# Reading 24 modulation tiles during the attentions instead of during the second block's first projection

### What does this kernel compute?

```python
def reference(x, ...):
    x = first_block(x, ...)          # two _layer calls
    return second_block(x, c_2, ...)

def _layer(x, ...):
    h = _rms_norm(x, g_pre)
    proj = jnp.einsum('bsd,de->bse', h, w_in)
    ...                              # three attentions: grouped, latent, neighbourhood
    y = jnp.einsum('bse,ed->bsd', jnp.concatenate([o_a, o_b, o_c], axis=-1), w_out)
    return x + _rms_norm(y, g_post)

def second_block(x, c, w_ada, b_ada, ...):
    c_act = jax.nn.silu(c)
    mod = (c_act @ w_ada[l] + b_ada[l]).reshape(B, 6, 1, D)
    shift1, scale1, gate1, shift2, scale2, gate2 = jnp.moveaxis(mod, 1, 0)
    h = rmsnorm(x, g_norm_mix[l]) * (1.0 + scale1) + shift1
    ... = split_cols(h @ w_in[l], IN_SIZES)
    o_nsa = nsa_attention(...)       # compressed, selected and window branches
    o_ret = retention(...)
    x = x + gate1 * (jnp.concatenate([o_nsa, o_ret], axis=-1) @ w_out[l])
    h2 = rmsnorm(x, g_norm_ffn[l]) * (1.0 + scale2) + shift2
    x = x + gate2 * peer_ffn(h2, ...)
```

### What was edited?

The 24 tiles leave the loop of TM2. Each of the two attentions of the first block takes eight: two after `maxima(1)`, two after `normalise(0)`, two after `normalise(3)`, two after `normalise(4)`. The second block's sparse attention takes the last eight: three after the zero-padded key copy, three after the compressed values, two after the compressed probabilities. GpSimd issues the loads in the same order; in the first block the first two are issued ahead of the neighbourhood bias and the other six behind it. The number of tiles, their size and the work on each are the same. The tiles are taken in order of the matrix, so the cuts at which the sums are finished move too, and the second cut is finished later.

```diff
--- before.py
+++ after.py
@@ -77,15 +77,15 @@
 ADA_UNIT = DM // 2
 ADA_UNITS = MODS * KD * 2
 
-ADA_TM, ADA_FM, ADA_WO = 20, 20, 16
-ADA_LAYER = ADA_TM + ADA_FM + ADA_WO
-ADA_TM2, ADA_FM2, ADA_WO2 = 24, 40, 16
-A_TM2 = LAYERS * ADA_LAYER
-A_FM2 = A_TM2 + ADA_TM2
-A_WO2 = A_FM2 + ADA_FM2
+ADA_TM, ADA_FM, ADA_ATT, ADA_WO = 20, 20, 8, 16
+ADA_LAYER = ADA_TM + ADA_FM + ADA_ATT + ADA_WO
+ADA_FM2, ADA_NSA, ADA_WO2 = 40, 8, 16
+A_FM2 = LAYERS * ADA_LAYER
+A_NSA = A_FM2 + ADA_FM2
+A_WO2 = A_NSA + ADA_NSA
 assert A_WO2 + ADA_WO2 == ADA_UNITS
 
-MOD_CUTS = (0, A_TM2 // 2, A_WO2 // 2, ADA_UNITS // 2)
+MOD_CUTS = (0, A_FM2 // 2, A_WO2 // 2, ADA_UNITS // 2)
 
 
 A_Q, A_K, A_V, B_CQ, C_V, B_CKV, B_KR, TM_W = 0, 1024, 1280, 1536, 2048, 2560, 2816, 3072
@@ -1315,6 +1315,8 @@
                 rsqrt([(msq[:, 0:20], ssq[:, 0:20], HD), (msq[:, 20:22], ssq[:, 20:22], 512),
                        (msq[:, 22:24], ssq[:, 22:24], 256)], msq, rsq, qrs_done)
                 modulation(l * (ADA_LAYER // 2) + ADA_TM // 2, ADA_FM)
+                l_att = l * (ADA_LAYER // 2) + (ADA_TM + ADA_FM) // 2
+                modulation(l_att, 2)
 
                 pool.wait_ge(unit_done, l * (LAYER_G * R) + (TM_G + FM_G) * R)
                 pool.sem_inc(pool_passed, 1)
@@ -1323,10 +1325,11 @@
                 pool.wait_ge(c1_ready, 16)
                 nb8 = nbias.rearrange("p a b c -> p (a b) c")
                 pl.tensor_tensor(nb8, nb8, c1("nbr")[:, None, :].to_broadcast([P, 8, SEQ]), ALU.add).then_inc(bias_masked, 1)
+                modulation(l_att + 1, ADA_ATT - 2)
                 pool.wait_ge(o_done, ROUNDS * (l + 1))
                 pool.sem_inc(pool_passed, 1)
                 pool.dma_start(gpost, g_post[l]).then_inc(gpost_ready, 16)
-                modulation(l * (ADA_LAYER // 2) + (ADA_TM + ADA_FM) // 2, ADA_WO)
+                modulation(l_att + ADA_ATT // 2, ADA_WO)
 
                 pool.wait_ge(tm_free, l * TM_N + (TM_N + 2))
                 pool.sem_inc(pool_passed, 1)
@@ -1337,7 +1340,7 @@
             pool.dma_start(area(C2, CONST2_W), const2).then_inc(c2_ready, 16)
             pl.memset(kcz, 0.0).then_inc(zeroed, 1)
             rstd_of(LAYERS, sq_done, prs_done)
-            modulation(A_TM2 // 2, ADA_TM2 + ADA_FM2)
+            modulation(A_FM2 // 2, ADA_FM2)
             pool.wait_ge(unit_done, G_CMP * R)
             for w in range(2):
                 pl.memset(cmp_in[w], 0.0).then_inc(zeroed, 1)
@@ -1345,6 +1348,7 @@
             for i in range(2):
                 pool.dma_start(decay3[i].rearrange("p a b -> p (a b)"),
                                decays[:, i * (DECAY_W // 2):(i + 1) * (DECAY_W // 2)]).then_inc(decay_ready[i], 16)
+            modulation(A_NSA // 2, ADA_NSA)
             pool.wait_ge(nss_done, 1)
             rsqrt([(hs, hs, NSA_D)], hs, cw, nrs_done)
             pool.wait_ge(nss_done, 2)
@@ -1592,8 +1596,11 @@
                     p4 = prob[buf].rearrange("p h t k -> p (h t) k")
                     tt(p4, p4, rinv[:, buf, 0:4].unsqueeze(2).to_broadcast([P, 4, SEQ]), ALU.mult).then_inc(p_ready, 1)
 
+                l_att = l_ada + (ADA_TM + ADA_FM) // 2
                 maxima(0)
                 maxima(1)
+                modulation(l_att, 0)
+                modulation(l_att, 1)
                 gl = l * LAYER_G + TM_G + FM_G
                 dve.wait_ge(unit_done, gl * R + 2)
                 for t in range(T):
@@ -1607,6 +1614,8 @@
                 dve.wait_ge(kpe_full, l + 1)
                 v.tensor_copy(kpT[0:64, :], ps[0:64, 7, 0:SEQ]).then_inc(kpe_done, 1)
                 normalise(0)
+                modulation(l_att, 2)
+                modulation(l_att, 3)
                 dve.wait_ge(qpt_full, l + 1)
                 v.tensor_copy(qpT[0:64].rearrange("p a b -> p (a b)"), ps[0:64, 4:6, :].rearrange("p a b -> p (a b)")).then_inc(qpt_done, 1)
                 dve.wait_ge(unit_done, gl * R + R)
@@ -1617,6 +1626,9 @@
                         normalise(j + 1)
                     else:
                         low(gl + LAT_G, 0).then_inc(lo_done, 1)
+                    if j in (2, 3):
+                        modulation(l_att, 2 * j)
+                        modulation(l_att, 2 * j + 1)
                     if j < ROUNDS - 2:
                         maxima(j + 2)
                     dve.wait_ge(pv_full, ROUNDS * l + (j + 1))
@@ -1633,7 +1645,7 @@
 
                 for j in range(WO_G * R):
                     next_low(g0 + j // R, j % R)
-                    modulation(l_ada + (ADA_TM + ADA_FM) // 2, j)
+                    modulation(l_att + ADA_ATT // 2, j)
                     i, c = j // R, j % R
                     if i and c == R - 2:
                         if i == 1:
@@ -1672,8 +1684,6 @@
             with dve.Fori(0, TM2_G) as i:
                 for c in range(R):
                     next_low(i + G_TM2, c)
-                    for h in (2 * c, 2 * c + 1):
-                        modulation(i * R + A_TM2 // 2, h)
 
             def column_slots(i, begins=False, ends=False):
                 for j in range(2 * R):
@@ -1702,14 +1712,14 @@
                             last = tt(cmp_in[w][rows, half * 2 + gp, 16 * a:16 * a + 16, :], src,
                                       pe_cols[rows, w, 16 * a:16 * a + 16].unsqueeze(2).to_broadcast([64, 16, NCMP]), ALU.add)
                 last.then_inc(cin_done, 1)
-                if w == 0:
-                    take_modulation(1)
             dve.wait_ge(zeroed, 4)
             for br, chunk in ((0, KS), (1, KW)):
                 for half in range(2):
                     rows = slice(half * 64, half * 64 + 64)
                     last = v.tensor_copy(kz[rows, br, half * 2:half * 2 + 2, :], PF2[rows, chunk:chunk + 2, :])
             last.then_inc(kz_done, 1)
+            for j in range(3):
+                modulation(A_NSA // 2, j)
             dve.wait_ge(kc_full, 1)
             for half in range(2):
                 rows = slice(half * 64, half * 64 + 64)
@@ -1720,6 +1730,8 @@
             dve.sem_inc(lo_done, R)
             v.tensor_copy(vcmp[0:NCMP].rearrange("p a b -> p (a b)"), ps[0:NCMP, 6, 0:4 * NSA_D]).then_inc(vc_done, 1)
 
+            for j in range(3, 6):
+                modulation(A_NSA // 2, j)
             dve.wait_ge(cs_full, 1)
             cp = cprob.rearrange("p a b -> p (a b)")
             st(stt(cp, ps[:, 7, 0:T * NSA_HEADS * NCMP], NSA_D ** -0.5, c2("cmp_bias"), ALU.mult, ALU.add))
@@ -1740,6 +1752,9 @@
             dve.wait_ge(ct_full, 1)
             v.tensor_copy(cprobT[0:NCMP, 16:32, :].rearrange("p a b -> p (a b)"),
                           ps[0:NCMP, 4:8, :].rearrange("p a b -> p (a b)")).then_inc(ct_done, 1)
+            for j in range(6, ADA_NSA):
+                modulation(A_NSA // 2, j)
+            take_modulation(1)
             dve.wait_ge(cpv_full, 1)
             st.done()
             tt(onsa, ps[:, 0:4, :].rearrange("p b (j d) -> p (b j) d", d=NSA_D),
```

### Where does the old version spend its time?

The page is one execution under the profiler, slowest core; times in us unless marked ns, Lnnn a source line. Parts: engine busy times, 40 slices in busy tenths (PEclk is TensorE's granted clock), DMA queues, the critical chain, the costliest instruction groups (busy, mean ns, idle before and its releaser), DMA issues. The chain is left out here.

```text
span 3232.7 us, 45992 instructions
## 1 busy us (share of the span) xinstructions
PE 3048.0 (94%) x17110; PEld 2612.0 (81%) x17110; DVE 2215.1 (69%) x2748; ACT 1273.4 (39%) x1461; POOL 153.6 (5%) x246
## 2 busy tenths in 40 slices
PE   6999899999898999889998999999999999999997
PEld 5888688887777888888888988888888878877785
DVE  4586666675676665566569678745885478899744
ACT  4343444443443332334433334443344443444343
POOL 0011010101011001010000000000000000000000
PEclk9999999999999999899999999999999999999998
DMA  7866367664568775007444444455445544445453
GB/s 276 275 219 230 150 248 262 247 250 170 205 231 279 275 281 226 5 27 270 173 143 156 169 147 178 169 195 182 156 175 178 193 169 170 176 161 180 169 191 123
DMA packets 99163, 620.55 MB, mean 192 GB/s; under 512 B 10992, under 2 KB 11120, under 8 KB 36208
## 3 DMA queue, kind: packets, MB, share of 16 engines
q1 hardware_dynamic: 70112, 509.88, 44.2%
q0 software_dynamic: 28944, 109.25, 9.1%
HBM read 616.99 MB, written 2.10 MB: 192 GB/s over the span
## 5 line engine op out<-in xcount | busy, mean ns | idle before, releaser
L1416 DVE TENSOR_TENSOR wl<-ring,wh 128x2048 fp32r<-128x2048 f32 x468 | 1066.4, 2279 | 672.8 <-ACT wh L907 398.1
L907 ACT ACTIVATE wh<-ring 128x2048 fp32r<-128x2048 f32 x468 | 894.9, 1912 | 1377.4 <-PE ps L491 688.3
L489 PE MATMUL ps<-hhl,wh 128*128 128x512 f32 x3200 | 1154.1, 404 | 23.2 <-DVE wl L1416 19.4
L491 PE MATMUL ps<-hhl,wl 128*128 128x256 f32 x3200 | 902.8, 282 | 0.0
L489 PEld LDWEIGHTS ps<-hhl,wh 128*128 128x128 f32 x3200 | 607.2, 190 | 172.8 <-DVE wl L1416 21.6
L491 PEld LDWEIGHTS ps<-hhl,wl 128*128 128x128 f32 x3200 | 611.1, 191 | 0.0
L476 PE MATMUL ps<-wh,hhl 128*128 128x512 f32 (+1 forms) x864 | 336.1, 389 | 16.9 <-DVE wl L1416 12.1
L477 PE MATMUL ps<-wl,hhl 128*128 128x512 f32 (+1 forms) x864 | 333.4, 386 | 0.0
L478 PE MATMUL ps<-wh,hhl 128*128 128x512 f32 (+1 forms) x864 | 333.0, 385 | 0.0
L1432 DVE SCALAR_TENSOR_TENSOR aring<-aring,BIG 128x1024 f32<-128x1024 f32 x192 | 234.2, 1221 | 40.4 <-DMA aring<-in_ada 39.0
L822 PE MATMUL ps<-wh,stage_h 128*128 128x512 f32 x768 | 205.7, 390 | 4.1 <-issue 2.0
(11 more groups left out here) (252 smaller groups left out, 3240.0 us busy)
## 6 DMA issues: line engine op xcount, KB each, us to landing
ring<-in_stream SPq DMA_DIRECT2D x480, 1024.0 KB, 4.8
aring<-in_ada POOLq DMA_DIRECT2D x192, 512.0 KB, 4.8
X<-in_x SPq DMA_DIRECT2D x1, 2048.0 KB, 12.0
BIG<-in_nbr_bias POOLq DMA_DIRECT2D x2, 1024.0 KB, 5.1
BIG<-in_g_post POOLq DMA_DIRECT2D x2, 1024.0 KB, 7.2
out<-X SPq DMA_DIRECT2D x2, 1024.0 KB, 4.0
BIG<-in_decays POOLq DMA_DIRECT2D x2, 768.0 KB, 5.4
BIG<-in_cond SPq DMA_DIRECT2D x1, 1024.0 KB, 14.0
```

Source lines behind the costliest of these rows:

```text
L489: mm(ps[:, 4 + c, :], wh[:, c % 2, w], hhl[:, k, :, :].rearrange("p a b -> p (a b)"), start=(k == 0), stop=False, skip_group_check=True)
L491: last = mm(ps[:, 4 + c, 0:SEQ], wl[:, c % 2, w], hh[:, k, :], start=False, stop=(k == KD - 1), skip_group_check=True)
L907: return nc.scalar.activation(o, i, func, **kw)
L1416: return tt(blocks(wl[:, c % 2, :], cols), blocks(ring[:, c, :], cols), blocks(wh[:, c % 2, :].bitcast(F32), cols), ALU.subtract)
```

### What were the times without the change?

| | us |
|---|---|
| median of 3 runs (3232.79 to 3238.96) | 3233.33 |
| profiled execution, its own time | 3234.34 |
| its span in the profile | 3232.7 |
| TensorE busy | 3048.0 (94%) |
| VectorE busy | 2215.1 (69%) |
| ScalarE busy | 1273.4 (39%) |
| GpSimd busy | 153.6 (5%) |
| all 192 modulation tiles on VectorE | 234.2, 1221 ns each |

### What was predicted before the run?

The prediction took DMA bandwidth, through VectorE's queue order, to bound the second block's first projection. It set 13.5 us saved against about 1.5 paid, net 12 us, giving 3221 us, range 3217 to 3228.

### Faster or slower?

The kernel needs nearly the same time, 0.38% less.

The changed kernel takes 3223.05 us (median of 12 runs, 3213.54 to 3229.07) against 3235.51 us before (12 runs, 3231.47 to 3240.18): a ratio of 0.9962, 95% interval 0.9952 to 0.9973, which is 12 us less, with 9 to 16 us in the interval. The profiled executions differ by 14.6 us (spans 3218.1 and 3232.7); they are single ones, so that difference is read by stretch and not as a whole.

The account below looks back on a forecast made before the run.

Parts of the forecast that it names:

- the two terms of the sum: Whole kernel: 13.5 us saved in the second block's first projection, less about 1.5 us paid where the tiles land.
- This stage is bound by DMA bandwidth: Second block's first projection: 2 MB from HBM per unit, 302 GB/s, DMA engines 87% busy, set its pace through VectorE's queue order.
- The other half of the sentence: Second block's first projection: VectorE idles 18.4 us until tiles land, each wait delaying the next low half TensorE needs.
- About 11 units fall from 6.69 to between 5.36 and 5.6 us, 12 to 14.6 us: Second block's first projection: without tiles, about 11 units get faster, saving 12 to 14.6 us, all on the path to the end.
- The yardstick: First block's output projection: same unit with one tile each, read as 367 matmuls in 82 us, 5.36 us a unit.
- 0 to 0.5 us a layer for the attentions: First block's attentions: tile pairs of two times 1.22 us go into VectorE's gaps; only the tightest gap's pair costs.
- The third tile costs 0 to 2 us, the others fit longer gaps: Sparse attention: three tiles in an 8.73 us gap, the third fetched only after the first is used; others cost nothing.
- the 1.5 us forecast as paid: Attentions and sparse attention: about 1.5 us total price of the moved tiles, set against 13.5 us saved.

### Why the forecast of the time held and its reason did not

**The time.** 3221 us was forecast, 3217 to 3228, faster with a chance of 0.87. Measured: 3223.05 us, ratio 0.9962 (0.9952 to 0.9973). The stage and the sign were right. The limit that was named for the stage was wrong, and the two terms of the sum were each too large by about as much, which was luck.

**The main cause.** Before, every unit of the second block's first projection took two modulation tiles through a ring of two slots. A slot could be used again only after VectorE had used its tile, GpSimd had issued the next load and the load had landed, about 7 us, while TensorE needs about 5.5 us for a unit (the changed kernel's low halves there follow in 43.71 us for eight steps, 960.19 to 1003.90). VectorE waited for tiles in program order, the next low half came late, and TensorE stood idle for 8.4 us in seven waits, which with the slower first matmuls behind each wait cost it 10.2 us. The change takes the tiles out of the stage, and from the stage's second low half to that of the next projection it takes 74.02 us in place of 84.89: 10.9 us. With the loads, their bytes and the work all left in the stage and four slots in place of two, the kernel took 3223.69 us (ratio 0.9959, 0.9944 to 0.9973), the changed one's time within the noise. With the multiplications alone put back into the stage it took 3222.55 us, and the stage 64.06 us in place of 64.09, so they cost nothing that shows.

**"This stage is bound by DMA bandwidth": failed.** The prediction read 302 GB/s and 87% busy DMA engines as a ceiling. With four slots the stage moved 338 GB/s at 90% and ran at TensorE's pace. The busy share told little: it was 0.86, 0.88 and 0.90 at 300, 326 and 338 GB/s. What should have been read was the ring: the issue of each load waits for VectorE's use of the tile before it in that slot, and 0.7 us until the issue, 4.9 us of landing in the median and 1.2 us of use make 6.8 us, and the low halves followed at 7.0 on average. The other half of the sentence, that the loss goes through VectorE's order, was right. The other traffic does enter through the landing time: with only the multiplications left out of the stage, the traffic rose to 326 GB/s and a tile's median landing from 4.9 to 6.2 us. The profiled stage won 4.1 us, and the kernel took 3227.71 us (ratio 0.9971, 0.9956 to 0.9985).

The Trainium skill, "DMA: Bandwidth & Descriptors", section "Anatomy of one DMA", fits the time of one DMA issued by GpSimd as about 2 us plus its bytes at 436 GB/s; an estimate by that page for a 0.5 MB tile is 3.2 us. This trace shows 4.9 us in the median for a tile beside the weight stream, and the measurement decides: the round is longer than that rule would make it.

In the changed kernel's sparse attention the traffic in slices of 1.25 us, 1250 to 1300 us, was:

```profile
GB/s 0 13 0 0 79 241 408 418 408 419 125 0 111 328 193 220 0 26 249 429 380 449 426 396 462 426 426 410 390 413 167 3 0 0 0 0 0 0 0 0
```

The eleven slices from 1273.75 to 1287.5 us show 380 to 462 GB/s, 419 in the mean. The Trainium skill, "Perfetto Trace Analysis", section "Roofline", puts the bound of one core's 16 DMA engines at about 435 GB/s; this trace agrees in the mean of the burst, with two of the slices above it. All of them are far above 302.

**"About 11 units fall from 6.69 to between 5.36 and 5.6 us, 12 to 14.6 us": too large.** It was 10.9 us. From the second unit's first matmul to ScalarE's last read of the sums the 11 units took 72.67 us before and 61.75 after, which is 6.61 and 5.61 us a unit. The 6.69 was thus 0.08 us too high, 0.9 us in all, and the middle of the forecast (13.5 us, a unit of 5.46) 0.15 us too low, 1.6 us in all. The yardstick was the first block's output projection. Its unit, read as 5.36 us from a count of matmuls over a window, takes 5.46 us by its low halves (871.34 to 915.06 us for eight steps in the kernel before), all at a granted clock of 1.00. The changed stage runs at the same 5.46 us from its third low half on, but it begins with a slow stretch in either kernel (0.66 from 951 to 956 us before, 0.70 after, part of it at the 1.2 GHz level), behind the wait of 3.1 us for the second low half.

**"0 to 0.5 us a layer for the attentions": right up to the last normalisation, open behind it.** At the same clock the second layer's attention took 60.02 us up to its last normalisation, before 60.03, and the first layer's 60.01 and 60.03. The rest, up to the last product with the gate, took 11.5 us in place of 8.9 in the second layer and 10.2 in place of 8.9 in the first, at a lower granted clock. With all 24 tiles left out it took 10.6 and 10.1 us, so most of that comes without any tile. About 1 us in the second layer may be a price of the tiles: from its first step to the second low half of the next block's first projection the two traces with tiles in the attention (the changed kernel, and it with the multiplications put back as well) take 187.6 us, the four without 186.4 to 186.7. Two single executions do not settle it.

**"The third tile costs 0 to 2 us, the others fit longer gaps": partly wrong.** The third tile landed 4.3 us after VectorE came to it, just in time, and cost nothing. The fifth and sixth, which were taken to be safe in a gap of 11.14 us, were used 8 and 9.4 us after their issue, and VectorE's next step began 1.3 us later than before. Four 1 MB weight units are requested together there, within 2.1 us from 1271.27 us on, and the slices of 380 to 462 GB/s above are this burst. The delay was gone one step later. With all 24 tiles left out the kernel took 3222.07 us, within 1 us of the changed kernel, which the spread of the runs leaves uncertain by some 5 us. So the 1.5 us forecast as paid are neither seen in the times nor ruled out by them; the traces leave about 1 us open, in the second layer's attention.

**The sum.** 13.5 saved less 1.5 paid was forecast, 12; the traces show 10.9 saved in the stage and little or nothing paid. Both terms were too large, and they cancelled. The profiled pair differs by 14.6 us, of which 3.6 lie behind the sparse attention, where both kernels do the same; the twelve runs of each kernel spread over 9 and 16 us.

### What carries over to other kernels?

Before calling a stage bound by bandwidth, follow one slot: use, issue, landing, next use. If that round, divided by the slots and multiplied by the tiles of a step, is longer than the step, more slots can give the time back without moving anything. Here the round was 7.0 us, two tiles a step through two slots, against a step of 5.5 us, and two more slots gave 3223.69 us where moving 24 tiles gave 3223.05. Work that is moved into gaps of a chain costs little as long as another engine's result is awaited behind the gap anyway, as in the attentions here up to the last normalisation (60.02 us against 60.03). Check that its loads do not meet a burst of others, such as a whole ring freed at once, which made two tiles land 8 and 9.4 us after their issue.

### What did the runs show that was not expected?

The mean busy share of the DMA engines hardly moves between 300 and 338 GB/s (0.86 to 0.90), so here it did not say how much room was left.

TensorE's clock falls to its 1.2 GHz level for a few microseconds in the attentions in some executions and not in others. In 820 to 830 us of the second layer's attention, behind short bursts with waits of up to 3.3 us, the mean granted clock was 1.00 before, 0.66 in the changed kernel and 0.83 with all 24 tiles left out (in this order; the columns are the stretch, its length, busy us and instructions of TensorE, of its weight loads, of VectorE, ScalarE and GpSimd, then clock, DMA share and GB/s):

```profile
820.00:830.00 10.00, 5.57 (x33) 4.79 (x33) 3.82 (x7) 5.81 (x11) 0.00 (x0) 1.00 0.00 0
820.00:830.00 10.00, 6.86 (x22) 5.51 (x23) 2.09 (x3) 4.42 (x8) 0.00 (x0) 0.66 0.00 0
820.00:830.00 10.00, 5.64 (x21) 4.62 (x22) 2.86 (x5) 5.15 (x11) 0.00 (x0) 0.83 0.00 0
```

In the changed kernel eight transposes took 1.91 us there in place of 1.04, and eight matmuls 3.78 in place of 1.99. It looks like a price of the tiles, but the dip comes without them too: with all 24 left out the attention, from its first maxima to its last product with the gate, took 70.57 us against 68.93 before and 71.54 in the changed kernel. In the first layer's attention (370 to 380 us) the clock was 0.83 in the changed kernel, with the tiles left out, and with four slots, which has no tile there. Whether the tiles make the dip longer in the second layer is not shown. Differences of 1 to 3 us between single profiles must be set against the clock first.
